# Modulation rows in pairs with shared sums, key stacking freed of C's halves, and five reorderings at the layer boundary and the end

### What is the reference?

```
for l in range(2):                                  # DEPTH
    mod_x = silu(c) @ w_mod[l] + b_mod[l]           # 1024 -> 3072: shift, scale, gate
    mod_c = silu(c_ctx) @ w_mod[l] + b_mod[l]
    hx = rms_norm(x, norm_w[l]) * (1 + scale_x) + shift_x      # latents
    hc = rms_norm(ctx, norm_w[l]) * (1 + scale_c) + shift_c    # 256 context tokens
    parts: B, C, U, Z (512 each), q 512, k 128, v 128, zb 512, ga 1024, gb 1024 = h @ w_in[l]
    attn  = windowed grouped-query attention (+-128 tokens and all context, sink logit)
    y_a   = ((B * conv3(C * U)) * silu(Z)) @ w_a_out[l]
    y_b   = (attn * silu(zb)) @ w_b_out[l]
    m     = sigmoid(ga) * y_a + sigmoid(gb) * y_b
    x     = x + gate_x * (m @ w_o[l])               # the context likewise, in layer 0 only
return rms_norm(x, final_norm_w)
```

### Which lines change?

Rows and sums: a "row" item now holds both tiles of a pair, and pairs are put into groups (1 pair in the opening, 4 for layer 0's gate, 6 and 6 for layer 1). `silu_p` is widened so that each tile's two results land in partition rows of their own, all tiles of a group are accumulated into one 128 x 128 area, ACT copies it once for each group, and one matmul sums the whole group. C's halves (the fourth split tile) get a tensor `fourth` in the place of `szb` (zb's result) instead of `kS`, and the wait of the key stack goes. The last square of the latents is added ahead of the context part of `w_o` 5, the last square of the context ahead of layer 1's first norm; at the very end PE adds the last square by a second matmul instead of DVE's addition. "rstd" and "own" of layer 1 stand ahead of the context parts of `w_o` 6 and 7, and the context's "stat" one projection later. "msplit" goes by single parts, the latents of blocks 6 and 7 ahead of their context. In the opening the first k block goes ahead of the second pair of rows, and v's split and first blocks come later.

```diff
 GROUPS, ROWS = 4, 32
+LATE = 6
-V_ALL = V_SEL + 2
+V_ALL = V_SEL + 4 * LATE
+SHIFTS = 4 * LATE - 2
+M_ORDER = [(d, n) for d in range(KT - 2) for n in range(2)] + [(d, n) for n in range(2) for d in (KT - 2, KT - 1)]
...
             def modulate(n=1):
-                for _ in range(n):
-                    if not rows and firsts:
-                        at, i = firsts.pop(0)
-                        pair = self.pair(at, i, i + 1)
-                        rows.extend([("row", pair, 0), ("row", pair, 1)])
-                    if rows:
-                        if len(due) and rows[0][2] == 0:
-                            it.append(("modsum", due.pop(0)))
-                            if it[-1][1].n == KT + KT // 2 - 1:
-                                it.append(("modv", 0, 2 * KT, 3 * KT))
-                                continue
-                        it.append(rows.pop(0))
-                        if it[-1][2]:
-                            due.append(it[-1][1])
+                credit[0] += n
+                while firsts and credit[0] >= 2:
+                    credit[0] -= 2
+                    if due:
+                        it.append(("modsum", due.pop()))
+                        if it[-1][1].tiles()[-1].layer == 0:
+                            it.append(("modv", 0, 2 * KT, 3 * KT))
+                    at, i, size = firsts.pop(0)
+                    pair = self.pair(at, i, i + 1, size)
+                    it.append(("row", pair))
+                    if len(pair.group.pairs) == size:
+                        due.append(pair.group)
...
-                it += [("stat", 0, 0), ("rstd", 0, 0), ("table",)] + rows_at(0) + [("spread",)] + summed(0) + rows_at(1)
-                it += first("k", 0) + summed(1) + first("v", 0) + rows_at(2) + first("k", 1) + summed(2)
-                it += first("v", 1) + rows_at(3) + first("k", 2) + summed(3) + first("v", 2) + first("q", 0)
...
+                it += [("stat", 0, 0), ("rstd", 0, 0), ("table",)] + rows_at(0) + [("spread",)] + summed(0)
+                it += first("k", 0) + rows_at(1) + summed(1) + rows_at(2) + first("k", 1) + summed(2)
+                it += first("v", 0) + first("v", 1) + rows_at(3) + first("k", 2) + summed(3) + first("v", 2)
...
-                it += [wo[KT - 3][1], ("stat", 1, 0)]
+                it += [("added", 0, 0), wo[KT - 3][1], ("stat", 1, 0)]
                 while due:
                     it.append(("modsum", due.pop(0)))
-                it += [("modv", 1, 0, 3 * KT), wo[KT - 2][1], ("rstd", 1, 0), ("own",)]
+                it += [("modv", 1, 0, 3 * KT), ("rstd", 1, 0), ("own",), wo[KT - 2][1]]
                 qs.append(queries(3))
-                it += [wo[KT - 1][1], ("norm", 1, 0, 0, 1)] + qs[0][0] + [("stat", 1, 1), ("table",)]
-                it += [("norm", 1, 0, 1, 3)] + qs[1][0] + [("norm", 1, 0, 3, 5)] + qs[2][0] + [("norm", 1, 0, 5, 7)]
-                it += qs[3][0] + [("norm", 1, 0, 7, 8), ("rstd", 1, 1)]
+                it += [wo[KT - 1][1], ("added", 0, 1), ("norm", 1, 0, 0, 1)] + qs[0][0] + [("norm", 1, 0, 1, 2)]
+                it += [("stat", 1, 1), ("table",)] + qs[1][0] + [("norm", 1, 0, 2, 4)] + qs[2][0]
+                it += [("norm", 1, 0, 4, 6)] + qs[3][0] + [("norm", 1, 0, 6, 8), ("rstd", 1, 1)]
...
-                    it += [("msplit", 0), ("msplit", 1), ("msplit", 2), wb[0], ("msplit", 3), ("msplit", 4), wb[1]]
-                    it += [("msplit", 5), ("msplit", 6), wb[2], wb[3], ("msplit", 7)]
+                    split = [("msplit", d, n) for d, n in M_ORDER]
+                    it += split[:6] + [wb[0]] + split[6:10] + [wb[2]] + split[10:13] + [wb[1]] + split[13:14]
+                    it += [wb[3]] + split[14:]
...
-        it.append(("final",))
+        it += [("added", 1, 0), ("final",)]
...
-        placed = [(at["modk", 0], None), (at["norm0", 0], at["norm0", 0]), (at["norm0", 2], at["norm0", 2]),
+        placed = [(at["modk", 0], None), (at["norm0", 1], at["norm0", 1]), (at["norm0", 2], at["norm0", 2]),
...
-        z5 = zone([("early", [P, EARLY, KT * P], F32)], [("szb", [P, PAIRS, MIX], F32)])
+        z5 = zone([("early", [P, EARLY, KT * P], F32)], [("fourth", [P, 2, KT * P], F32R)],
+                  [("szb", [P, PAIRS, MIX], F32)])
...
-            return kS[:].rearrange("p a g k -> p (a g k)")[:, x * KT * P:(x + 1) * KT * P]
+            return fourth[:, x]
...
                     for before in plan.mid_last[:4]:
                         wait_raw_free(act, before)
-                else:
-                    wait_used(act, plan.split[WS])
...
-                    pair, e = item[1:]
-                    if e:
+                    pair, group = item[1], item[1].group
+                    if pair is group.last():
                         act.wait_ge(row_done, pair.tiles[1].mod + 1)
-                        wait(act, mod_done, pair.n)
-                        act.activation(rows_s[:], rows_of(pair), ACT.Copy).then_inc(rows_kept, 1)
+                        wait(act, mod_done, group.n)
+                        act.activation(rows_s[:], rows_of(group), ACT.Copy).then_inc(rows_kept, 1)
...
-                    pair, e = item[1:]
-                    t = pair.tiles[e]
-                    wait_raw(pe, t)
-                    wait(pe, rows_kept, pair.n)
-                    if not pair.early():
+                    pair, group = item[1], item[1].group
+                    wait(pe, rows_kept, group.n)
+                    if not group.early():
                         wait(pe, modv_ready, pair.rows_after)
+                    for e, t in enumerate(pair.tiles):
+                        wait_raw(pe, t)
...
-                    for e, t in enumerate(pair.tiles):
-                        at = 2 * (t.layer * 3 * KT + t.i)
-                        last = pe.matmul(pM[:, at:at + 2], rows_s[:, e * P:(e + 1) * P], vec[:, V_SEL:V_SEL + 2],
-                                         start=True, stop=True)
+                    pe.matmul(pM[:, at:at + 2 * len(tiles)], rows_s[:], vec[:, V_SEL:V_SEL + 2 * len(tiles)],
+                              start=True, stop=True).then_inc(mod_done, 1)
...
+                elif kind == "added" and item[1]:
+                    wait_added(pe, 1, KT - 2, 0)
+                    pe.wait_ge(pt_lo, plan.rounds)
+                    pe.matmul(pS[:, 0:BLK], ones[:], acc[:, 0:BLK], start=True, stop=False)
                 elif kind == "final":
-                    wait_added(pe, 1, KT - 1, 0)
-                    pe.wait_ge(pt_lo, plan.rounds)
-                    pe.matmul(pS[:, 0:BLK], ones[:], acc[:, 0:BLK], start=True, stop=True)\
+                    pe.wait_ge(sq_ready, sq_before(1, KT - 1, 0) + 1)
+                    pe.matmul(pS[:, 0:BLK], ones[:], tg[:, (KT - 1) % 2, 0:BLK], start=False, stop=True)\
                         .then_inc(sum_done, 1)
```

More of the change, by code:

```diff
@@ L112, with __init__, tiles, last @@
 class Pair:
-    def __init__(self, n, layer, tiles):
-        self.n, self.layer, self.tiles = n, layer, tiles
-        self.rows_after = self.sum_after = 0
+    def __init__(self, n, tiles, group):
+        self.n, self.tiles, self.group = n, tiles, group
+        self.place = 2 * len(group.pairs)
+        group.pairs.append(self)
+        self.rows_after = 0
+class Group:
+    def __init__(self, n, size):
+        self.n, self.size, self.pairs = n, size, []
+        self.sum_after = 0
+    def tiles(self):
+        return [t for pair in self.pairs for t in pair.tiles]
     def early(self):
         return self.n < KT
+    def last(self):
+        return self.pairs[-1]
 class Step:
@@ L142, in __init__ @@
     def __init__(self):
-        self.items, self.tiles, self.pairs, self.steps = [], [], [], []
+        self.items, self.tiles, self.pairs, self.groups, self.steps = [], [], [], [], []
         self.mods = self.sums = self.rounds = 0
@@ L390, in number @@
                         self.th_tiles.append(t)
-            if item[0] == "stat" and item[1] or item[0] == "final":
-                part = self.last("wo", *((1, None) if item[0] == "final" else (0, None)), n=item[2] if item[0] == "stat" else 0)
+            if item[0] == "added" and item[1] == 0:
+                part = self.find("wo", 0, KT - 1).parts[item[2]]
                 part.added, adds = adds, adds + 1
@@ new lines, in _ @@
+                    wait(pe, rows_kept, group.n)
+                    if not group.early():
+                        wait(pe, modv_ready, pair.rows_after)
+                    for e, t in enumerate(pair.tiles):
+                        wait_raw(pe, t)
+                        at = SHIFTS - 2 * (pair.place + e)
+                        for k in range(KT):
+                            g = k % GROUPS
+                            last = pe.matmul(rows_of(group)[g * ROWS:(g + 1) * ROWS], silu_p[:, k, at:at + ROWS],
+                                             raw_tile(t)[:, k * P:(k + 1) * P],
+                                             start=(k < GROUPS and pair.place + e == 0),
```

(11 more changed lines are left out.)

85 lines of the change are left out of this document (38 added, 47 removed).

### What did one profiled run look like?

The page is one execution under the profiler, slowest core; times in us unless marked ns, Lnnn a source line. Parts: engine busy times, 40 slices in busy tenths (PEclk is TensorE's granted clock), DMA queues, the critical chain, the costliest instruction groups (busy, mean ns, idle before and its releaser), DMA issues.

```text
span 724.4 us, 15516 instructions; the slowest of 8 cores (720.2 to 724.4 us)
## 1 busy us (share of the span) xinstructions
PE 674.6 (93%) x5410; PEld 646.4 (89%) x5410; DVE 382.9 (53%) x857; ACT 266.8 (37%) x596; POOL 1.5 (0%) x11
## 2 busy tenths in 40 slices
PE   2699799999999999999999999998999699999995
PEld 1478699999999999999999999998998699999995
DVE  0466667657647667565554532246343677664423
ACT  4544543534443533443343312215322344323212
POOL 0000000000000000000000000000000000000000
PEclk9899899999999999999999999999999899999998
DMA  8975040221312212121322793433234143976671
GB/s 216 322 241 185 5 142 30 94 83 59 117 60 88 89 59 89 59 88 60 117 88 86 223 320 109 165 117 117 88 118 146 34 168 102 255 232 210 197 231 30
DMA packets 26619, 94.93 MB, mean 131 GB/s; under 512 B 2864, under 2 KB 4528, under 8 KB 26416
## 3 DMA queue, kind: packets, MB, share of 16 engines
q1 hardware_dynamic: 26400, 91.31, 38.9%
q10 hardware_dynamic: 144, 2.63, 1.2%
HBM read 93.40 MB, written 0.52 MB: 130 GB/s over the span
## 4 chain that ended last, share of the span: by engine, by line
PE 79%; DVE 7%; DMA 5%; issue 4%; ACT 3%; SPq 1%; DVEq 0%; ACTq 0%
PE pp L1507 17%; PE pp L1509 16%; PE pp L1508 16%; PE pp L1517 11%; DMA mid<-wt 5%; PE pS L1650 3%; PE pM L1545 2%; PE pS L1636 2%; PE pS L1637 2%; PE pp L1661 1%; PE pp L1662 1%; PE pM L1556 1%; PE pp L1591 1%; PE pS L1545 1%; PE pp L1596 1%
## 5 line engine op out<-in xcount | busy, mean ns | idle before, releaser
L1507 PE MATMUL pp<-hS,ws 128*128 128x256 f32 (+2 forms) x768 | 242.5, 316 | 8.4 <-DVE ws L1125 5.4
L1509 PE MATMUL pp<-hS,ws 128*128 128x256 f32 (+2 forms) x768 | 238.7, 311 | 0.0
L1508 PE MATMUL pp<-hS,ws 128*128 128x256 f32 (+2 forms) x768 | 238.2, 310 | 0.0
L1507 PEld LDWEIGHTS pp<-hS,ws 128*128 128x128 f32 x768 | 145.6, 190 | 14.3 <-issue 14.3
L1508 PEld LDWEIGHTS pp<-hS,ws 128*128 128x128 f32 x768 | 146.3, 190 | 0.0
L1509 PEld LDWEIGHTS pp<-hS,ws 128*128 128x128 f32 x768 | 146.0, 190 | 0.0
L1125 DVE TENSOR_TENSOR ws<-raw,ws 128x1024 fp32r<-128x1024 f32 x49 | 59.8, 1221 | 12.3 <-ACT ws L825 12.2
L825 ACT ACTIVATE ws<-raw 128x1024 fp32r<-128x1024 f32 x49 | 51.6, 1054 | 29.6 <-PE pp L1509 29.4
L996 ACT ACTIVATE tg<-pp 128x384 f32<-128x384 f32 (+2 forms) x48 | 18.3, 383 | 101.1 <-PE pp L1509 74.9
L1423 DVE TENSOR_TENSOR pt<-pS,pt 128x512 fp32r<-128x512 f32 (+1 forms) x56 | 31.4, 609 | 20.9 <-ACT pt L1050 20.9
L1507 PE MATMUL pp<-yS,ws 128*128 128x384 f32 (+1 forms) x128 | 40.4, 316 | 0.0
(11 more groups left out here) (202 smaller groups left out, 1032.4 us busy)
## 6 DMA issues: line engine op xcount, KB each, us to landing
raw<-wt SPq DMA_DIRECT2D x99, 512.0 KB, 4.4
mid<-wt SPq DMA_DIRECT2D x34, 512.0 KB, 6.0
more<-wt SPq DMA_DIRECT2D x27, 512.0 KB, 5.5
xs<-xs_in SPq DMA_DIRECT2D x4, 642.0 KB, 10.6
x<-xs_in ACTq DMA_DIRECT2D x1, 2568.0 KB, 16.2
early<-wt SPq DMA_DIRECT2D x4, 512.0 KB, 15.2
xo<-xo_in SPq DMA_DIRECT2D x4, 254.0 KB, 11.6
out<-h_own SPq DMA_DIRECT2D x2, 256.0 KB, 2.5
```

The source lines that it names most:

```text
L1507: pe.matmul(o, hi, a[:, 0, k, c], start=first, stop=False)
L1508: pe.matmul(o, hi, a[:, 1, k, c], start=False, stop=False)
L1509: last = pe.matmul(o, lo, a[:, 0, k, c], start=False, stop=end)
```

### How long did it take before?

| what | value |
|---|---|
| three runs | 725.44, 725.96, 741.41 us; median 725.96 us |
| profiled execution | 726.0 us, span of its slowest core 724.4 us (cores 720.2 to 724.4 us) |
| PE busy | 674.6 us (93% of the span) |
| DVE, ACT busy | 382.9 us (53%), 266.8 us (37%) |
| DMA | 94.93 MB, mean 131 GB/s |
| mean granted PE clock | 0.976 to 0.989 of full speed |

### What happened to the run time?

Change in run time: -2.8%.

The changed kernel takes 705.85 us (median of 4 runs, 705.05 to 706.08); the ratio to the kernel before is 0.9723, 95% interval 0.9706 to 0.974. Forecast were 710 us, range 705.5 to 716.5.

The account below looks back on a forecast made before the run. PE was taken to bound the long 104 to 400 us stretch, with waits at four places and the end elsewhere. Nine terms summed to 15.95 us, taking 726.0 to 710 us; range 705.5 to 716.5.

Parts of the forecast that it names:

- rival (c): Nothing new waits: steps 8 and 13 cost under 1 us together, the opening gives 1.7; 706.5 us, chance 0.13.
- Key stacking: Ahead of zb: moving C's halves shortens PE's wait and may keep the clock up; gain 6.2 us, bounds 3.0 and 6.5.
- The later sums: Later row pairs, mostly in attention: fewer sum instructions on PE, rows' own cost unchanged; gain 6.0 us.
- At step 8: Attention step 8: with a row and sum gone, PE waits for DVE's split of the transposed probabilities; loss 0.65 us.
- At step 13: Attention step 13: layer 1's first rows wait for DVE's modv, loss 1.65 us; half a clock fall, 0.75 us more.
- The opening: Opening: eight shorter sums gain 1.7 us, later second pair of rows costs some; net gain 1.0 us, bounds 0.3 and 1.7.
- Weights after the attention: Behind the attention: PE comes 0.9 us sooner to a row already waiting for its load; loss 0.3 us.
- m's latents: Split of m behind block 7: latents first shortens PE's 2.03 us wait; gain 1.0 us, bounds 0.5 and 1.2.
- The boundary: Layer boundary: earlier latents' sum, reciprocal and own tokens, later DVE chain unchanged; gain 4.5 us, bounds 3.0 and 5.2.
- (a): zb's half stays late behind the second key part, and the clock falls as before; 713.3 us, chance 0.12.
- (b): Layer boundary loses half its 4.5 us in ACT's queue, and the gain at m's split is hidden; 713 us, chance 0.11.
- (d): Attention stretch: pairs hold raw buffers, so later loads stop PE; 742 us at 2 us a pair, chance 0.02.

### Why the prediction came out, step by step

The mechanism held for the key stacking, the two new waits, the boundary and the end. The time lies in the range, 4 us below the forecast, but under the 707 to 713.5 us that the prediction worked out from its own items: it is inside through the room that was left for rival (c), whose condition did not hold. Terms 2, 7 and 8 came out larger than forecast and term 5 with the wrong sign, so a part of this is misses that cancel. Gains below are means of the eight cores of the two profiled executions.

1. **Key stacking**, 6.2: right. 4.76 us to zb and 1.7 us of clock behind it are 6.5; the rest of the 2.37 us is a row that moved on.
2. **The later sums**, 6.0: mis-sized, and its step on the rows failed. The stages hold 10.0 us for it: 0.67 ahead of step 0, 2.97 between steps 0 and 19 (the stage's 0.05 and the 2.92 us that items 3 and 4 took there), and 6.4 behind (8.66 less the 2.3 us of items 6 and 7). "The rows' own 16 instructions a tile are as many as before" was true and not enough: 16 breaks went with them, 5.3 us. What is left for the sums is 4.7, where 6.0 stood: a sum's 0.43 us were not all PE's, as part of a sum takes the place of the gap that a row would have ahead of it, and 0.33 were left.
3. **At step 8**, -0.65: 0.78 us. Right.
4. **At step 13**, -1.65 and half a clock fall: 1.75 to 1.84 us on all cores, and the clock fell behind it on two of eight, where steps 13 to 14 took 15.99 us in place of 14.45 to 14.52; that is 0.4 us on average and nothing on the slowest core. In the later run of the same kernel it fell there on no core. The same wait of the same program lets the clock fall on some cores only, which agrees with the Trainium skill's rule (TensorE: Matmul & The Clock Gate, Part 1) that the prediction weighed.
5. **The opening**, +1.0: the wrong sign, -1.5 us. The sums' half was right (forecast 1.7, found 2.0). The order's half was priced by the rows that move (0.7) and took 3.5: PE waits for ACT at two more places, and the clock falls again behind them on half of the cores.
6. **Weights after the attention**, -0.3: the load that was 1.04 us late is no longer waited for. That is a gain of 1.1 us on core 0, outside the term's bounds, but the rows were taken from that core and no other had this wait: on average 0.1. Which brought the load in time, the rows' place or the order of the loads, was not told apart.
7. **m's latents**, 1.0: the wait came out, 2.03 became 0.43 + 0.56 us, 1.04. But the clock was misread: behind 2.03 us it stayed up on cores 0 and 5 alone. On the six others it fell, as here on core 1,

```profile
504.29 0.66 PE L1507 MATMUL pp<-hS,ws 128*128 128x384 f32 x1 [2.02 <-DVE hS L718]
```

   where core 0 has 0.42 us for the same matmul, and the two weight tiles around this wait took 18.1 to 18.2 us in place of 16.7. Behind the shorter waits it falls on no core, another 1.1 us on average.
8. **The boundary**, 4.5: 6.0. The reciprocal came 2.8 us after PE had ended the latents (forecast 2.9), w_o 7's update 9.5 (9.8). The last part was taken as a block of 21.2 us that "keeps its operations". From w_o 7's update to the second reciprocal it takes 19.96 now: it had held a wait of DVE for ACT's root of the context and table load, 2.47 us before and 1.33 now, since the root stands in another place among the norms.
9. **The end**, 0.6: 0.5.

Not in the sum: 0.4 us behind layer 1's first value matmul, ahead of which PE waits 1.8 us for the norms.

Of the rivals, (a), (b) and (d) did not come: zb's half is done before the second key part, the boundary kept its gain, and no row of the attention stretch waits for a load. (c) is nearest in time, 706.5 us, but its condition did not hold: both new waits came in full and the opening gave nothing. Nearly the right number, for other reasons.

### What carries over to other kernels?

Ask of small matmuls in another tile form not only how many there are, but how often PE's stream is broken for them: that the rows stand together was worth 5.3 us here, that the sums are fewer and shorter 4.7. Work taken out of an idle time is not free to move: the waits that stay let the clock fall, and what stands behind them runs at the lower level. Read a wait, and the clock behind it, on all cores: core 0, from which the prediction took its rows, was the only one that waited for the late load and one of two whose clock stayed up behind 2.03 us. And before a chain of dependent steps is carried over as one block, look for the waits inside it.

### What did the runs show of the hardware?

- Going from 128x128 to 128x32 matmuls and back costs PE 0.33 us in this kernel, found three ways (rows, +16 breaks, -4 breaks).
- Behind one and the same wait the granted clock falls on some cores and stays on others: on two of eight behind the 1.75 to 1.84 us at step 13, on six behind the 2.02 us at the split of m before the change, on six behind the 3.01 us ahead of the context's sum; behind 5.35 us ahead of zb it fell on all.
- The record of the granted clock can be wrong. For core 6 of the changed kernel it says 1.00 in 28 to 46 us, while the same form of matmul takes

```profile
42.37 0.66 PE L1616 MATMUL pp<-hS,ws 128*128 128x386 f32 x1
...
64.31 0.34 PE L1616 MATMUL pp<-hS,ws 128*128 128x386 f32 x1
```

  and the seven other cores show 0.50 in part of that time. The length of one form is the check.
